# A decoder block on eight cores: small loads first, bias rows in bf16, four more gate tiles early, and one group's normalised rows two blocks ahead

### What does this kernel compute?

```python
mod = silu(c) @ ada_w + ada_b
sh1, sc1, ga1, sh2, sc2, ga2 = split(mod, 6)
h = rmsnorm(x, ln_mix_g) * (1 + sc1) + sh1
q_lat, kv_lat, k_rope, q_s, k_s, v_s, gl_a, gl_b = split(h @ w_in)
y_mla = mla_attention(q_lat, kv_lat, k_rope, positions, ...)    # 8 heads, causal
y_swa = swa_attention(q_s, k_s, v_s, positions, sinks, rel_bias) # 16 heads, window 128
merged = sigmoid(gl_a + b_a) * (y_mla @ w_o_mla) + sigmoid(gl_b + b_b) * (y_swa @ w_o_swa)
x = x + ga1 * (merged @ w_o)
h = rmsnorm(x, ln_mlp_g) * (1 + sc2) + sh2
x = x + ga2 * (square(relu(h @ w_ff1)) @ w_ff2)
return rmsnorm(x, ln_final_g)
```

### Which lines change?

- The loads of hv, relT, eoh and the sinks are issued before the first projection weights (wkvxf) in place of after them; the second x block is issued before the ada loads 0 and 1.
- ScalarE copies wkvxf to bf16, the shift is split into a bf16 value and a bf16 rest, and the four bias rows become bf16 products with two columns, which a VectorE sum adds up. The exponential of the sinks waits for the bias rows.
- Gate products are made in all of the rounds 16 to 31 (16 tiles in place of 12), so the merge stage reads one more gate from SBUF.
- For the last group, the row scaling into PSUM (VectorE) is issued two blocks ahead of the shift (ScalarE).
- The output staging lies over h2 in place of a space of its own; the placing search may take more trials.

```diff
-        S.dma("sp", wkvxf, kc_src(win_d, 0, QC + KVC), "wkvx", writes=["wkvxf"])
         S.dma("sp", hv, hv_d, "c4", writes=["hv"])
         S.dma("sp", relT[0:32, :], relT_d, "c5", writes=["relT"])
         S.dma("sp", eoh[0:32, :], eoh_d, "c6", writes=["eoh"])
         for gg in range(2):
             S.dma("sp", esink[64 * gg:64 * gg + 64, :], sinks_d[:, 8 * gg:8 * gg + 8].partition_broadcast(64), "c8",
                   writes=["esink"], group=True)
+        S.dma("sp", wkvxf, kc_src(win_d, 0, QC + KVC), "wkvx", writes=["wkvxf"])
...
-        x_load(0)
+        for i in range(2):
+            x_load(i)
         for i in (0, 1):
             ada0_load(i)
-        for i in range(1, NXB):
+        for i in range(2, NXB):
             x_load(i)
...
+        for q in range(2):
+            act(wkvb[:, 4 * q:4 * q + 4, :], wkvxf[:, 4 * q:4 * q + 4, :], AF.Copy, ["wkvxf"], [("wkvb", q)])
+        cp("dve", sh1s[:, :, 0], sh1, [("mod", 0), ("mod", 1)], [("sh1s", 0)])
+        tt("dve", sh1s[:, :, 1], sh1, sh1s[:, :, 0], ALU.subtract, [("mod", 0), ("mod", 1), ("sh1s", 0)], [("sh1s", 1)])
         for (col, c0, M) in blk_of:
             for kc in range(8):
-                mm(PS(6)[0:M, col:col + 1], wkvxf[:, kc, c0:c0 + M], sh1[:, kc:kc + 1], kc == 0, kc == 7,
-                   ["wkvxf", ("mod", 0), ("mod", 1)], [("ps", 6)])
-            cp("dve", bvk[0:M, col:col + 1], PS(6)[0:M, col:col + 1], [("ps", 6)], ["bvk"])
+                mm(PS(6)[0:M, 2 * col:2 * col + 2], wkvb[:, kc, c0:c0 + M], sh1s[:, kc, :], kc == 0, kc == 7,
+                   [("wkvb", kc // 4), ("sh1s", 0), ("sh1s", 1)], [("ps", 6)], sig=(kc == 7 and col == 3))
+        for (c0, c1, M) in ((0, 3, 128), (3, 4, 64)):
+            S.op("dve", lambda e, c0=c0, c1=c1, M=M: e.reduce_sum(
+                out=bvk[0:M, c0:c1], in_=PS(6)[0:M, 2 * c0:2 * c1].rearrange("p (a b) -> p a b", b=2),
+                axis=mybir.AxisListType.X), reads=[("ps", 6)], writes=["bvk"], cost=0.2)
...
-        act(esink, esink, AF.Exp, ["esink"], ["esink"])
+        act(esink, esink, AF.Exp, ["esink", "bvk"], ["esink"])
...
-                elif r < 28:
+                elif r < 32:
                     q = r - 16
                     gate_tile(q // 8, q % 4, q // 4 % 2)
...
-                        if 2 * m + x >= 3:
+                        if 2 * m + x >= 4:
...
-        o_ost = A.alloc(2 * 8 * 512 * 4, 9, 9, "ost")
+        o_ost = o_h2
...
                     if hf == 0 and i4 == 0 and 3 <= n_ < 11:
-                        h2_apply(3, (n_ - 3,))
+                        if n_ == 3:
+                            h2_norm(3, 0)
+                            h2_norm(3, 1)
+                        h2_shift(3, n_ - 3)
+                        if n_ - 1 < 8:
+                            h2_norm(3, n_ - 1)
                     ff1_tile(w, s, fg0, 4 * i4 + fl, fl, g)
```

More of the change, by code:

```diff
@@ L381, in solve @@
         order = list(best[2])
-        for _ in range(400):
+        for _ in range(3000):
             if best[0] <= self.limit:
@@ L554, in build_program @@
         S.dma("sp", gains, gains_d, "c2", writes=["gains"])
+        S.dma("sp", hv, hv_d, "c4", writes=["hv"])
+        S.dma("sp", relT[0:32, :], relT_d, "c5", writes=["relT"])
+        S.dma("sp", eoh[0:32, :], eoh_d, "c6", writes=["eoh"])
+        for gg in range(2):
+            S.dma("sp", esink[64 * gg:64 * gg + 64, :], sinks_d[:, 8 * gg:8 * gg + 8].partition_broadcast(64), "c8",
+                  writes=["esink"], group=True)
         def kc_src(w, c0, c1):
@@ L563, in build_program @@
         S.dma("sp", wkvxf, kc_src(win_d, 0, QC + KVC), "wkvx", writes=["wkvxf"])
[L564 to L569, removed]
         o_ada0 = A.alloc(4 * 8192, 0, 0, "ada0")
@@ L665, in build_program @@
         bvk = cons(F32, 4)
+        sh1s = cons(BF16, 16, [8, 2])
+        o_wb = A.alloc(8 * (KVC + QC) * 2, 0, 0, "wkvb")
+        wkvb = V(o_wb, BF16, 8 * (KVC + QC), [8, KVC + QC])
+        for q in range(2):
+            act(wkvb[:, 4 * q:4 * q + 4, :], wkvxf[:, 4 * q:4 * q + 4, :], AF.Copy, ["wkvxf"], [("wkvb", q)])
+        cp("dve", sh1s[:, :, 0], sh1, [("mod", 0), ("mod", 1)], [("sh1s", 0)])
+        tt("dve", sh1s[:, :, 1], sh1, sh1s[:, :, 0], ALU.subtract, [("mod", 0), ("mod", 1), ("sh1s", 0)], [("sh1s", 1)])
         blk_of = ((0, 0, 128), (1, 128, 128), (2, 256, 128), (3, 384, 64))
@@ L1161, in build_program @@
         qsT = [V(o, BF16, 4 * T, [4, T]) for o in o_qs]
-        o_gr = A.alloc(12 * 512 * 4, 4.6, 5, "graw")
-        graw = V(o_gr, F32, 12 * 512, [12, 512])
+        o_gr = A.alloc(16 * 512 * 4, 4.6, 5, "graw")
+        graw = V(o_gr, F32, 16 * 512, [16, 512])
         ksT = V(o_ks, BF16, T)
@@ L1341, in build_program @@
                 for x, (gt, gk) in enumerate(((gA, "gA"), (gB, "gB"))):
-                    if 2 * m + x < 3:
+                    if 2 * m + x < 4:
                         act(gt, graw[:, 8 * m + 4 * x + g, :], AF.Sigmoid, [("graw", m, g, x), "small"], [(gk, tb)],
@@ L1377, in tail_ones, with h2_norm, h2_shift @@
             act(rst[q % 2][:, 0:w], rst[q % 2][:, 0:w], AF.Exp, [("rst", q % 2)], [("rst", q % 2)], scale=-0.5)
+        def h2_norm(g, kc):
+            cs = slice(512 * g, 512 * g + 512)
+            tt("dve", PS(6 + kc % 2)[:, :], x1[:, kc, cs], rst[g % 2], ALU.mult, [("x1", g, kc), ("rst", g % 2)],
+               [("ps", 6 + kc % 2)])
+        def h2_shift(g, kc):
+            act(h2[:, kc, 512 * g:512 * g + 512], PS(6 + kc % 2)[:, :], AF.Identity, [("ps", 6 + kc % 2), "mod2"],
+                [("h2", g)], scale=gm2[:, kc:kc + 1], bias=sh2[:, kc:kc + 1])
         def h2_apply(g, kcs=range(8)):
-            cs = slice(512 * g, 512 * g + 512)
             for kc in kcs:
[L1382 to L1387, removed]
+                h2_norm(g, kc)
+                h2_shift(g, kc)
         xre_load(1)
@@ L1420, in build_program @@
         it2 = 0
-        o_ost = A.alloc(2 * 8 * 512 * 4, 9, 9, "ost")
+        o_ost = o_h2
+        if S.live:
+            S.region(o_ost, 2 * 8 * 512 * 4, ["ost"])
         def final_apply(q, kcs=range(8)):
```

### What did one profiled run look like?

The page is one execution under the profiler, slowest core; times in us unless marked ns, Lnnn a source line. Parts: engine busy times, 40 slices in busy tenths (PEclk is TensorE's granted clock), DMA queues, the critical chain, the costliest instruction groups (busy, mean ns, idle before and its releaser), DMA issues.

```text
span 1358.5 us, 20199 instructions; the slowest of 8 cores (1353.1 to 1358.5 us)
## 1 busy us (share of the span) xinstructions
PE 1252.3 (92%) x6826; PEld 588.7 (43%) x6826; DVE 627.5 (46%) x849; ACT 649.8 (48%) x924; POOL 200.4 (15%) x174
## 2 busy tenths in 40 slices
PE   0599798999999999998899999979999999999997
PEld 0344344445454553332344444434444444444445
DVE  0549665655565333444322223653443443443457
ACT  0258788889889417777322223853003103202343
POOL 3000355310045001000342320010000000000000
PEclk9889899999999999999899999999999999999999
DMA  9993756130283206020462333383223205000015
GB/s 170 213 122 55 136 135 125 48 63 1 32 119 83 33 0 55 1 28 34 97 76 28 32 59 93 94 118 69 31 26 68 31 1 92 3 1 1 1 62 187
DMA packets 97507, 89.12 MB, mean 66 GB/s; under 512 B 37200, under 2 KB 83072, under 8 KB 97280
## 3 DMA queue, kind: packets, MB, share of 16 engines
q0 software_dynamic: 72640, 51.03, 28.3%
q1 hardware_dynamic: 24768, 36.81, 8.5%
HBM read 127.02 MB, written 8.41 MB: 100 GB/s over the span
## 4 chain that ended last, share of the span: by engine, by line
PE 85%; DVE 5%; ACT 4%; issue 4%; DMA 2%; SPq 1%; DVEq 0%; ACTq 0%; POOL 0%; POOLq 0%
PE psb L468 85%; ACT arena L473 3%; DVE arena L477 2%; DVE arena L496 1%; DMA arena<-sinks 1%; DVE arena L1045 1%; SPq L276 1%; DVE psb L477 0%; DMA scr<-arena 0%; DVE arena L500 0%; ACT L473 0%; DVE arena L486 0%; DVEq L315 0%; ACTq L315 0%; POOL arena L477 0%
## 5 line engine op out<-in xcount | busy, mean ns | idle before, releaser
L468 PE MATMUL psb<-arena 128*128 128x512 bf16 (+7 forms) x6826 | 1252.3, 347 | 98.4 <-ACT arena L473 52.8
L468 PEld LDWEIGHTS psb<-arena 128*128 128x128 bf16 (+3 forms) x6826 | 588.7, 101 | 761.8 <-issue 216.0
L473 ACT ACTIVATE arena<-psb 128x1024 bf16<-128x1024 f32 (+5 forms) x595 | 434.2, 787 | 413.9 <-PE psb L468 411.0
L477 DVE TENSOR_TENSOR arena<-psb,arena 128x512 f32<-128x512 f32 (+2 forms) x222 | 145.1, 660 | 276.3 <-ACT arena L473 181.4
L477 DVE TENSOR_TENSOR arena<-arena 128x512 bf16<-128x512 f32 (+3 forms) x150 | 111.1, 742 | 159.8 <-ACT arena L473 159.3
L496 DVE SCALAR_TENSOR_TENSOR arena<-psb,arena 128x512 f32<-128x512 f32 (+1 forms) x168 | 121.8, 725 | 136.0 <-PE psb L468 135.8
L473 ACT ACTIVATE arena<-arena 128x512 f32<-128x512 f32 (+4 forms) x211 | 139.3, 675 | 89.0 <-DVE arena L496 63.8
L473 ACT ACTIVATE arena<-psb,arena 128x512 f32<-128x512 f32 (+2 forms) x113 | 79.9, 709 | 156.9 <-PE psb L468 143.2
L500 DVE CAST arena<-psb 64x512 bf16<-64x512 f32 (+1 forms) x134 | 92.1, 688 | 86.2 <-PE psb L468 84.9
L477 POOL TENSOR_TENSOR arena<-arena 128x512 bf16<-128x512 f32 (+1 forms) x56 | 96.9, 1730 | 229.3 <-DVE arena L477 113.0
L1045 DVE RECIPROCAL arena<-psb 64x512 f32<-64x512 f32 x20 | 67.1, 3355 | 26.5 <-PE psb L468 25.9
(11 more groups left out here) (14 smaller groups left out, 32.9 us busy)
## 6 DMA issues: line engine op xcount, KB each, us to landing
arena<-w_ff POOLq DMA_DIRECT2D x16, 1024.0 KB, 10.9
arena<-ada_w POOLq DMA_DIRECT2D x12, 1024.0 KB, 15.1
arena<-xo SPq DMA_DIRECT2D x16, 512.0 KB, 4.8
arena<-xo SPq DMA_DIRECT2D x4, 2048.0 KB, 8.1
out<-arena SPq DMA_DIRECT2D x12, 512.0 KB, 3.0
arena<-xo POOLq DMA_DIRECT2D x4, 1024.0 KB, 29.5
arena<-xs POOLq DMA_DIRECT2D x4, 1024.0 KB, 31.9
arena<-xs SPq DMA_DIRECT2D x8, 512.0 KB, 4.4
```

The source lines that it names most:

```text
L468: S.op("pe", lambda e: e.matmul(out, lhsT=lhsT, rhs=rhs, start=start, stop=stop), reads=R, writes=Wr, sig=sig, cost=cost_of("pe", out, lhsT))
L473: S.op("act", lambda e: e.activation(out=out, in_=in_, func=func, **kw), reads=R, writes=Wr, cost=cost_of("act", out))
L477: S.op(eng, lambda e: e.tensor_tensor(out=out, in0=in0, in1=in1, op=op), reads=R, writes=Wr, cost=cost_of(eng, out, in0, in1))
```

### What were the times without the change?

| what | before |
| --- | --- |
| median of 3 runs | 1360.99 us (1359.23 to 1580.57) |
| profiled execution, its own time | 1360.09 us |
| its span, slowest core | 1358.5 us |
| TensorE busy | 1252.3 us (92%) |
| VectorE busy | 627.5 us (46%) |
| ScalarE busy | 649.8 us (48%) |
| chain that ended last, TensorE's share | 85% |

### What happened to the run time?

The kernel now needs 1.5% less time.

The changed kernel takes 1341.14 us, the kernel before beside it 1359.97 us: a ratio of 0.9853, with a 95% interval of 0.9829 to 0.9878. It is faster by 1.5%, about 20 us, clear of the noise and short of 2%; the forecast was 1328 us.

The account below looks back on a forecast made before the run. Up to about 98 us the prediction saw waits on loads and short chains, behind that TensorE nearly everywhere. Start, gate products and last group's normalised rows summed as 1361 - 20 - 5 - 8 = 1328 us, range 1314 to 1347.

Parts of the forecast that it names:

- likeliest case: Whole kernel: faster by over 2%, chance 0.64, with 1328 us as the predicted time.
- 20 us from the start: First stage, up to the first projections and bias rows: 20 of 24 us counted as gained.
- 12 for the small loads: Start: ScalarE's wait for the sinks until 29.77 us goes, so the first projections begin 12 us earlier.
- 12 for the bias rows: Start: float32 bias rows take about 13.5 us of TensorE, bf16 products about 1 us, so 12 us go.
- 4 for full DMA engines: Start: x blocks come through DMA engines that are full there, so only 20 of 24 us count.
- 5 from the gate products made earlier: Merge stage loses 7 us of gate products; 2 us come back in late rounds; net 5 us.
- 8 from the last group's normalised rows: Last group's eight blocks: 22.8 us of alternating VectorE and ScalarE against TensorE's 13.9 us; two blocks ahead gains 8 us.
- side case: Whole kernel: only the start gains little, giving 1342 us, within 2%; chance of within 2% 0.32.
- worst case: Near 1366 us: reordered loads cost full DMA queues 8 us, newly placed memory 10 us in later stages; slower 0.04.

### Why was the prediction right in direction and too high in size?

The prediction was 1328 us (range 1314 to 1347), with the likeliest case more than 2% faster. The time is 1341.1 us: faster, within the range, and short of 2% (ratio 0.9853). It summed 20 us from the start (12 for the small loads, 12 for the bias rows, less 4 for full DMA engines), 5 from the gate products made earlier and 8 from the last group's normalised rows; the three measured about 8, 4 and 8 us. That the range held is due to its width: its upper end lay 19 us above the sum. What came out is the prediction's side case, in which only the start gains little, put at 1342 us; it met the time to 1 us without saying why the start would gain little.

**The main cause of the outcome.** The 13 us that are missing against the forecast lie in the start, which gave 8 us of its 20. The gain of about 20 us has two parts. The larger is the two late parts, the gate products made in earlier rounds and the last group's row scaling issued two blocks ahead: with both taken back the kernel took 1353.23 us, 12 us more than the 1341.14 us of the whole change. The other is the bias rows in bf16: with float32 rows alone put back, the kernel took 1345.5 us, some 4 to 6 us more, and the first reciprocal of the latent attention, right behind the first projections, went from 146.0 back to 153.55 us, against 153.95 us before the change. The new order of the loads gave nothing that shows: with the bf16 rows and the late parts but all loads in the old order the kernel took 1338.57 us. The 2 to 4 us that remain of the 20 are about the scatter of single runs (1337.08 to 1341.14 us for the whole change).

**The step that failed: 12 us for the small loads.** The prediction took ScalarE's wait for the sinks until 29.77 us as a wait of the whole stage. The first projections did begin 12 us earlier (46.12 to 34.55 us), near the forecast 33 to 34 us, but by luck: the projection weights, which were to set that start, had landed by 29.28 us, and TensorE waited for the first x block, until 34.55 us. What the stage waits for next is the bias rows (the shift times the first projection weights), and these need the ada loads 0 and 1, the modulation weights of the shift, which came at about 56 and 62.5 us. TensorE finished the first group of tokens earlier, idled 5.88 and 5.48 us before the two sets of ada products, and the lead was gone. With the small loads put back behind the weights, TensorE began at 46.59 us, filled the same time with the same products, began the bias rows 2 us later (66.68 for 64.73 us), and the kernel took 1340.51 us: no difference in time. At the first reciprocal the small loads are worth 1.4 us (147.4 to 146.0), or 2.75 us (144.9 to 142.15) where the second x block is out of the way, and not 12.

**A cost that was not priced by itself: the second x block ahead of the ada loads 0 and 1.** The prediction took 4 us off the start for full DMA engines, and named this block only in its worst case. With the block put back behind them, the last ada products ran at 57.55 in place of 62.77 us and the kernel took 1334.52 us, some 5 to 7 us less than with the change as it was made. The early block could not be used early: in TensorE's fixed order its projections stand behind the ada products and the bias rows, from 67.98 us on, though it landed at about 42.7 us, when its squares began. The Trainium skill, page "DMA: Bandwidth & Descriptors", section "Queues, rings and completion order", says that each DMA engine takes turns between the queues that have work for it. The trace agrees in so far as the sinks, issued ahead of the projection weights on SyncE's queue, landed in 7.5 us while GpSimd's queue was full of ada and x blocks; behind the weights on the same queue they had taken 16.8 us. Within GpSimd's queue, the added block ahead cost the last ada products 5.2 us (57.55 to 62.77).

**The term for the bias rows was right in kind, 12 us forecast and 7.5 to 9 us measured.** The rows shrank as forecast, from four runs of up to 3.54 us to 1.30 us in all. At the first reciprocal that gave 9.05 us with the old order of the loads (153.95 to 144.9) and 7.55 us with the new (153.55 to 146.0). The rest seems to go into limits that stand close behind: in a kernel that makes the shift from other ada loads, so that nothing waits for the loads 0 and 1, TensorE then waited 4.33 us for an x block and 4.75 us for VectorE, and the first reciprocal came at 141.95 us, as early as with the ada loads in the old order, and no earlier. What sets that floor, about 12 us below the kernel before, was not tried apart; in that kernel the granted clock also fell to 0.50 twice, from about 52 to 60 and 85 to 92 us.

**The late parts were sized well.** The merge stage lost 8.1 us (174.62 to 166.50) where 7 were forecast, and the attention rounds before it, which took over the four gate tiles, grew by 4.1 us (142.8 to 146.9) where 2 were put back: net 4 in place of 5. The feed-forward lost 7.8 us (the stretch between the same two points of the chain, 826.79 to 1285.55, 458.8 us, became 814.82 to 1265.81, 451.0 us) where 8 were forecast. Nothing of this was given back behind them: the kernel lost 12 us when both were taken back. The worst case of the prediction, later stages held up by the newly placed memory, did not show: behind the last reciprocal of the latent attention the kernel became 11.6 us shorter, about as much as the two parts together.

### What carries over to other kernels?

A wait at the head of a chain is worth only what is left until the next load on the same path arrives: before counting an earlier start as gain, find when each later input lands and whether the work in between has somewhere to go. Put loads into one queue in the order in which the engines' fixed instruction order uses them; a block that comes early but is used late holds up what is used first (here some 5 to 7 us). The late stages were priced well from the chain that ended last: taking the alternation of VectorE and ScalarE off the path gave 7.8 of the 8 us forecast, while moving work out of a stage that TensorE fills gave 8.1 us there, of which 4.1 came back where the work went.

### What did the runs show of the hardware that was not expected?

TensorE's clock fell in the first stage of both kernels. In the changed kernel the granted clock is 1.00 while the first group runs, falls to 0.50 (1.2 of 2.4 GHz) after the wait that began at about 45 us, and stays there through 68 us, in which TensorE does only short bursts. These are stretches of 4 us of the changed kernel (TensorE busy and products, its weight loads, VectorE, ScalarE, GpSimd, then granted clock, DMA share, GB/s):

```profile
40.00:44.00 4.00, 4.00 (x20) 1.78 (x19) 1.23 (x1) 1.30 (x1) 0.06 (x1) 1.00 1.14 285
...
52.00:56.00 4.00, 0.00 (x0) 0.00 (x0) 0.29 (x1) 0.00 (x0) 0.00 (x0) 0.50 1.09 239
...
68.00:72.00 4.00, 3.87 (x9) 1.09 (x9) 2.83 (x4) 3.21 (x5) 0.00 (x0) 0.53 1.19 170
72.00:76.00 4.00, 4.00 (x19) 1.79 (x19) 2.48 (x4) 1.49 (x3) 0.00 (x0) 1.00 1.20 146
```

When work is there again, the first 4 us hold 9 products, the next 19. Ten products at 0.21 us make an estimate of 2 us that the stage loses to the clock after the wait. The Trainium skill, page "TensorE: Matmul & The Clock Gate", section "Part 1: The HAM clock gate (the "warmup" mystery)", says that activity releases the lower clock; these rows agree.

The kernel before lost clock as well, later in the stage, while TensorE made the float32 bias rows and the first products behind them; its rows in the same order:

```profile
64.00:68.00 4.00, 3.59 (x18) 3.53 (x17) 0.16 (x1) 0.00 (x0) 0.00 (x0) 0.50 1.14 237
...
76.00:80.00 4.00, 4.00 (x11) 1.29 (x10) 1.14 (x1) 1.95 (x3) 0.00 (x0) 0.50 1.16 168
...
84.00:88.00 4.00, 4.00 (x19) 1.61 (x18) 1.48 (x3) 3.73 (x5) 0.00 (x0) 1.00 0.82 90
```

The first 4 us of projections shown hold 11 products here, and 19 once the clock is back. So the two prices of the bias rows, 3.54 us for a run in float32 and 1.30 us in all in bf16, were both taken at a granted clock of 0.50. With all loads in the old order the bf16 rows met a clock of 1.00 and took 1.08 us; for the float32 rows the traces read here show only 0.50.
